# Rounding the next group's input in slots 0 to 3 of a memory group instead of slots 2 to 5

## The diff under test

For the groups 2 to 7 of the memory (preparations 3 to 8) the four pieces are rounded in slots 0, 1, 2 and 3 of the group before, not in slots 2, 3, 4 and 5, on ScalarE and VectorE alike. Preparations 0 to 2 and the last one (the own rows) keep their slots. The store to `u_kept` and the load of the next `stage_g` are issued in the slot after the fourth piece, as before, so two slots earlier; the load for preparation 3 stays where it was, since it follows preparation 2. The load for the own rows moves from slot 125 to slot 123.

```diff
-PREP_AT = {0: -2, 1: -2, 2: 10}
-for _n in range(3, len(PREPS)):
-    PREP_AT[_n] = T_ML + 8 * (_n - 2) + (2 if _n <= GROUPS else 1)
 PREP_PIECES = W_PIECES = 4
+PREP_SLOTS = {2: (10, 11, 12, 13)}
+for _n in [*range(3, GROUPS + 1), len(PREPS) - 1]:
+    PREP_SLOTS[_n] = [T_ML + 8 * (_n - 2) + at for at in ((0, 1, 2, 3) if _n <= GROUPS else (1, 2, 3, 4))]
...
         for n in [*range(3, GROUPS + 1), len(PREPS) - 1]:
-            stage_at.setdefault(PREP_AT[n - 1] + PREP_PIECES, []).append(n)
+            stage_at.setdefault(PREP_SLOTS[n - 1 if n <= GROUPS else GROUPS][-1] + (1 if n <= GROUPS else 8 * GROUPS), []).append(n)
         for n in range(1, GROUPS + 1):
-            store_at[9 if n == 1 else PREP_AT[n] + PREP_PIECES] = n
+            store_at[9 if n == 1 else PREP_SLOTS[n][-1] + 1] = n
...
-            for n, at in PREP_AT.items():
-                for piece in range(PREP_PIECES):
-                    if n > 0 and at + piece == t and not from_dram(n):
+            for n, slots in PREP_SLOTS.items():
+                for piece, at in enumerate(slots):
+                    if at == t:
                         prep_high(n, piece)
...
-            for n, at in PREP_AT.items():
-                for piece in range(PREP_PIECES):
-                    if n > 0 and at + piece == t and not from_dram(n):
+            for n, slots in PREP_SLOTS.items():
+                for piece, at in enumerate(slots):
+                    if at == t:
                         (prep_low_own if n == len(PREPS) - 1 else prep_low)(n, piece)
```

More of the change, by code:

```diff
@@ L213 @@
 PREPS = [("own_halo", 0)] + [("ml", g) for g in range(GROUPS)] + [("sb", g) for g in range(GROUPS)] + [("own", 0)]
-PREP_AT = {0: -2, 1: -2, 2: 10}
-for _n in range(3, len(PREPS)):
-    PREP_AT[_n] = T_ML + 8 * (_n - 2) + (2 if _n <= GROUPS else 1)
 PREP_PIECES = W_PIECES = 4
+PREP_SLOTS = {2: (10, 11, 12, 13)}
+for _n in [*range(3, GROUPS + 1), len(PREPS) - 1]:
+    PREP_SLOTS[_n] = [T_ML + 8 * (_n - 2) + at for at in ((0, 1, 2, 3) if _n <= GROUPS else (1, 2, 3, 4))]
 def prep_buffer(n):
     return (n - 1) % 2
-def from_dram(n):
-    return 1 + GROUPS <= n <= 2 * GROUPS
 def preps_made(n):
```

## The computation

```python
u = _rmsnorm(h, pre_norm_w[i])
proj = u @ w_in[i]
sb_q, sb_k, sb_v, sb_z, ml_q, ml_k, ml_v, ml_o, ml_z, ml_i, ml_f = _split_cols(proj)
y_sb = _stick_breaking_attention(sb_q, sb_k, sb_v)               # 8 heads x 64, blocks of 128 keys
y_sb = _head_rmsnorm(y_sb, sb_norm_w[i], SB_HEADS) * silu(sb_z)
ml_q, ml_k = split(silu(_causal_conv([ml_q, ml_k], ml_conv_w[i], ml_conv_b[i])))
y_ml = _mlstm_chunkwise(ml_q, ml_k, ml_v, ml_i + bias, ml_f + bias)   # 4 heads x 128
y_ml = _head_rmsnorm(sigmoid(ml_o) * y_ml, ml_norm_w[i], ML_HEADS) * silu(ml_z)
h = h + _rmsnorm(concat([y_sb, y_ml]) @ w_out[i], post_norm_w[i])
h = h + sigmoid(h @ ple_w_gate[i] + ple_b_gate[i]) * (p[i] @ ple_w_up[i])
```

## Where the time went without the edit

| | before |
|---|---|
| device time, median of 3 runs | 701.64 us |
| the profiled execution's own time | 701.58 us |
| its span (core 2, the slowest) | 700.0 us |
| TensorE busy | 647.8 us (93%) |
| VectorE busy | 518.9 us (74%) |
| ScalarE busy | 390.4 us (56%) |
| GpSimd busy | 91.5 us (13%) |
| chain that ended last | PE 49%, DVE 24%, issue 12%, DMA 6%, ACT 5% |

### Profiler output for the unedited kernel

How to read it: one execution, slowest core, us unless ns; L and a number is a source line. 1 busy time by engine, 2 the same in 40 slices (tenths; PEclk the granted TensorE clock), 3 DMA queues, 4 the chain that set the end, 5 groups by cost and what they waited for, 6 DMA issues and landing times.

```text
span 700.0 us, 16218 instructions; the slowest of 8 cores (693.0 to 700.0 us)
## 1 busy us (share of the span) xinstructions
PE 647.8 (93%) x4835; PEld 616.6 (88%) x4835; DVE 518.9 (74%) x1437; ACT 390.4 (56%) x839; POOL 91.5 (13%) x124
## 2 busy tenths in 40 slices
PE   3977799999999999988899999999999999999897
PEld 3977699989898999987889999999999999998897
DVE  3587988878878788788789888777565567668384
ACT  5487544444444545366367777666454456676651
POOL 1400111010101020101000011111100100033450
PEclk9999899999999999999999999999999999999999
DMA  8996456161614350845040404040405037635911
GB/s 244 299 302 231 164 139 202 41 214 29 211 32 132 111 181 12 283 129 182 1 121 1 121 1 122 2 122 1 122 1 181 1 94 191 163 95 179 307 44 61
DMA packets 21189, 88.74 MB, mean 127 GB/s; under 512 B 3376, under 2 KB 5808, under 8 KB 15344
## 3 DMA queue, kind: packets, MB, share of 16 engines
q1 hardware_dynamic: 21104, 87.70, 40.6%
HBM read 68.82 MB, written 17.83 MB: 124 GB/s over the span
## 4 chain that ended last, share of the span: by engine, by line
PE 49%; DVE 24%; issue 12%; DMA 6%; ACT 5%; DVEq 2%; SPq 1%; ACTq 0%; POOL 0%; POOLq 0%
PE proj L850 35%; DVE conv_out L1539 4%; DVE acc L1684 3%; DMA gate_raw<-w_tiles 3%; DVE w_lo L628 2%; DMA stage_g<-x_groups 2%; PE bank L991 2%; PE bank L968 2%; PE bank L933 2%; DVE pml L1669 2%; DVE w_lo L624 2%; DVE conv_in L1480 2%; DMA stage<-x_own_t 1%; ACT w_hi L1121 1%; PE bank L915 1%
## 5 line engine op out<-in xcount | busy, mean ns | idle before, releaser
L850 PE MATMUL proj<-w_hi,u_lo 128*128 128x256 f32 (+2 forms) x592 | 192.8, 326 | 4.2 <-ACT res L1174 3.5
L850 PE MATMUL proj<-w_lo,u_hi 128*128 128x256 f32 (+2 forms) x592 | 185.6, 313 | 0.0
L850 PE MATMUL proj<-w_hi,u_hi 128*128 128x256 f32 (+2 forms) x592 | 185.4, 313 | 0.0
L850 PE MATMUL proj<-u_hi,w_lo 128*128 128x256 f32 x512 | 149.0, 291 | 4.9 <-DVE conv_in L1480 3.0
L850 PE MATMUL proj<-u_lo,w_hi 128*128 128x256 f32 x512 | 145.3, 284 | 0.0
L850 PE MATMUL proj<-u_hi,w_hi 128*128 128x256 f32 x512 | 145.1, 283 | 0.0
L850 PEld LDWEIGHTS proj<-w_hi,u_lo 128*128 128x128 f32 x592 | 117.3, 198 | 9.6 <-issue 4.7
L850 PEld LDWEIGHTS proj<-w_hi,u_hi 128*128 128x128 f32 x592 | 116.7, 197 | 5.5
L850 PEld LDWEIGHTS proj<-w_lo,u_hi 128*128 128x128 f32 x592 | 117.2, 198 | 4.4
L850 PEld LDWEIGHTS proj<-u_hi,w_lo 128*128 128x128 f32 x512 | 98.7, 193 | 5.6 <-issue 5.5
L850 PEld LDWEIGHTS proj<-u_lo,w_hi 128*128 128x128 f32 x512 | 98.7, 193 | 0.1
(11 more groups left out here) (217 smaller groups left out, 1370.6 us busy)
## 6 DMA issues: line engine op xcount, KB each, us to landing
w_in<-w_tiles SPq DMA_DIRECT2D x46, 512.0 KB, 6.9
stage_g<-x_groups SPq DMA_DIRECT2D x8, 1024.0 KB, 7.6
x_in<-x_rows SPq DMA_DIRECT2D x16, 512.0 KB, 8.9
u_kept<-u_hi SPq DMA_DIRECT2D x8, 1024.0 KB, 8.9
u_kept<-u_lo SPq DMA_DIRECT2D x8, 1024.0 KB, 11.9
u_hi<-u_kept SPq DMA_DIRECT2D x8, 1024.0 KB, 6.1
u_lo<-u_kept SPq DMA_DIRECT2D x8, 1024.0 KB, 9.3
gate_raw<-w_tiles SPq DMA_DIRECT2D x4, 1024.0 KB, 18.7
```

Source lines behind the costliest of these rows:

```text
L850: mm = pe.matmul(o, stationary(a, k), moving(b, k), start=(k == 0 and i == 0), stop=(k == depth - 1 and i == 2))
```

## Timing with the edit

Run time went down by 0.77%.

The ratio of the changed kernel to the kernel before is 0.9923, with a 95% interval of 0.9895 to 0.9950; at 701.6 us that is 5.4 us less, so about 696.2 us (the interval is 3.5 to 7.4 us). The work is the same: 16,218 instructions in either trace.

What follows compares the result with a forecast made beforehand. Two engines were taken to share the memory groups' bound, with at most 8.5 us in TensorE's gaps. Five sixths of its 5.9 us wait for a_col, about 5 us: 701.6 - 5 = 696.6 us, range 693.0 to 701.3 us.

Steps and rivals of the forecast that it cites:

- TensorE's once-a-group wait for a_col: Slot 6: the gates' cumulative sum waits for a_col on VectorE, 5.9 us in 6 waits, about 1.0 us a group.
- two of the four remainders leaving VectorE's run in slots 4 and 5: Third and fourth pieces, about 0.60 us each: 1.2 us less VectorE work ahead of a_col in each of six groups.
- the 5.9 us of TensorE's wait: Cap on the gain: VectorE wins up to 7.2 us, but TensorE gives back only its 5.9 us wait for a_col.
- The forecast's sixth for a wait that comes back: Only five sixths of TensorE's 5.9 us counted, about 5 us, since part may return as another wait.
- one piece of 0.6 us fits into either: Slots 0 and 1: VectorE's pauses, each over 1 us a group, can each take one piece of 0.6 us.
- a mean of just over 1 us: VectorE's waits for ScalarE: 7.1 us in 6 for its values, 6.0 us in 6 for its exponentials.
- The forecast that ScalarE's roundings cost nothing: Slots 0 and 1: ScalarE itself waits for TensorE, 42.3 us in 24 waits, so its two roundings cost nothing.
- The forecast way to slower: Third group's load lands late, ScalarE stalls in slot 0; with gates pushed, about 705 us; slower by over 1%: 0.05.
- The other half of that way: Two new pieces in slots 0 and 1 push the gates' chain by some 0.5 us a group.

## Looking back

### Why the prediction was right, and where a step missed

**The cause.** It was forecast that TensorE's once-a-group wait for a_col, the gates' sums, is owed to VectorE, and that two of the four remainders leaving VectorE's run in slots 4 and 5 shorten it. That is what happened and it is the main cause of the gain: on core 3, which is read here, the wait went from 5.9 to 0.3 us between 100 and 300 us, and the seven groups from the first a_col to the last from 230.2 us (cores on which the granted clock did not fall) to 225.6 us. It is the turning of a_col through TensorE that waits, and not the gates' cumulative sum, as the forecast calls it; that sum comes a slot earlier. With these two remainders cut to one column in 256 in the old order, and nothing moved, the groups took 223.8 us and the kernel 0.986 of its time. With only ScalarE's rounding moved there was no gain (a ratio of 1.0003), and with the transfers put back to their old slots all of it stayed (0.988, 225.6 us).

**The size.** Forecast were 5 us and 696.6 us; the ratio of 0.9923 is 5.4 us, about 696.2 us. That these are so close is in part luck, since three things that the forecast did not have nearly cancel. It took the 5.9 us of TensorE's wait as the most that could be won; with the two remainders nearly taken away the seven groups took 223.8 us, 6.4 us less than the 230.2 us of the cores before on which the clock did not fall. The pieces took about 1.7 us of that back in their new slots, which leaves 4.6 us. And the kernel before lost 1.2 to 2.8 us more on four of its eight cores, where the clock granted to TensorE fell to 0.50 (1.2 GHz) soon after a wait for a_col; no core of the changed kernel from 2 to 7 shows that between 95 and 300 us. The forecast's sixth for a wait that comes back was borne out in kind: TensorE's wait for pml, the weighted scores, rose from 1.1 to 2.4 us.

**The step that missed: "one piece of 0.6 us fits into either" of the pauses of slots 0 and 1.** It fits in slot 1 and not in slot 0. In slot 0 the piece is not 0.6 us but 1.35 us: VectorE first waits 0.42 us for ScalarE's rounding, and the remainder then holds it for 0.93 us and not 0.60, with GpSimd at work beside it. The pause that was to take it up was forecast by a mean of just over 1 us; on core 3 it is 0.75 to 0.80 us in three of the six groups and 0.62, 1.06 and 1.70 us in the others, so 0.60 us would have fitted. Slot 0 of the kernel before on core 3, VectorE's timeline (start, duration, what, idle before it):

```profile
224.77 0.29 DVE L1559 CAST kml<-conv_out 128x256 fp32r<-128x256 f32 x1
225.81 0.22 DVE L1489 SCALAR_TENSOR_TENSOR gate_i<-proj,rstd_col,bias_if 128x4 f32<-128x4 f32 x1 [0.75 <-ACT vml L1139]
```

The same place in the changed kernel, core 3, one group earlier:

```profile
188.63 0.28 DVE L1554 CAST kml<-conv_out 128x256 fp32r<-128x256 f32 x1
189.34 1.01 DVE L1444 TENSOR_TENSOR u_lo<-stage_g,u_hi 128x512 fp32r<-128x512 f32 x1 [0.42 <-ACT u_hi L1093]
190.27 0.21 DVE L1484 SCALAR_TENSOR_TENSOR gate_i<-proj,rstd_col,bias_if 128x4 f32<-128x4 f32 x1
```

From the start of the rounding of kml (the keys) to gate_i (the input gates) it was 1.04 us and is 1.64 us: the gates start 0.60 us later in such a group. The forecast that ScalarE's roundings cost nothing missed too: there is the 0.42 us of waiting for them, and with ScalarE's roundings alone moved the seven groups took about 0.9 us more than before (231.0 to 231.5 us on cores without a fall of the clock).

In slot 1 the piece is free on the gates' path: from the last gate logarithm, which goes to ScalarE, to the use of its exponential VectorE needs 2.25 us before and 2.24 us after, since the wait for ScalarE there shrinks from 0.90 to 0.29 us. Core 3, before and then after:

```profile
229.12 0.16 DVE L1619 TENSOR_TENSOR exps<-m_state,m_top 128x8 f32<-128x8 f32 x1
...
231.37 0.43 DVE L1626 TENSOR_TENSOR picks<-exps,cst 128x256 f32<-128x256 f32 x1 [0.90 <-ACT exps L1209]
```

```profile
193.94 0.16 DVE L1614 TENSOR_TENSOR exps<-m_state,m_top 128x8 f32<-128x8 f32 x1
...
196.18 0.42 DVE L1621 TENSOR_TENSOR picks<-exps,cst 128x256 f32<-128x256 f32 x1 [0.29 <-ACT exps L1204]
```

What the missed step cost is bounded by the run with the two remainders nearly taken away: 225.55 - 223.82 by the medians of the cores, about 1.7 us over six groups. ScalarE's roundings, which that run leaves in their old slots, are in it.

**The forecast way to slower** was a late load for the third group. It did not come: on core 3 ScalarE's roundings for the third group wait for no load, and the only wait for a load of stage_g between 30 and 320 us is one of 1.7 us ahead of the second group's, where it was 1.8 us before.

**The other half of that way**, two pieces that push the gates' chain, is real: the gates start 0.60 us later in most groups. It shows in the time when more is put there: with all four pieces in slots 0 and 1 the kernel took 0.9993 of its time, the wait for a_col having become one of 5.9 us for pml.

**Left open**: how the 0.60 us a group in slot 0 become only 0.3 us a group in the time. Nothing was run that moves the piece of slot 0 alone. It is not shown either that the wait for a_col brings the falls of the clock. The five before, and four more with only ScalarE's rounding moved, all come 0.7 to 2.0 us after such a wait, and between 95 and 300 us none comes on cores 2 to 7 of the changed kernel, nor on the eight cores of it with the old transfers, nor on the eight with the two remainders nearly taken away. But on other cores of the kernel before the same waits were followed by no fall.

### What to carry to other kernels

Where an engine at 80% of its time makes the bottleneck engine wait, find the stretch of its program in which it never pauses, and move work that nobody needs soon out of that stretch; the total need not change. Size the pause that is to take the work up in one ordinary period, and the work as it will be in that place, with the hand-over from the other engine and with what runs beside it: here 0.75 us of pause met 1.35 us of work that had been put at 0.6. Move no more than the pauses hold: two pieces out of four won 5.4 us, four pieces in two pauses nothing. And look at the granted clock core by core before a difference of a few microseconds is put down to a wait.

### What the hardware showed that was not expected

A remainder beside GpSimd's work is slower, and so is GpSimd. All 32 remainders of the kernel before took 0.68 to 0.69 us, none of them next to GpSimd's subtraction for kml. GpSimd's timeline in slots 0 and 1 of the changed kernel, core 3 (start, duration, what), beside the remainders that start at 189.34 and 194.22 us:

```profile
189.06 0.73 POOL L1980 TENSOR_TENSOR kml<-conv_out,kml 128x256 fp32r<-128x256 f32 x1 [2.76 <-DVE kml L1554]
189.75 0.65 POOL L1962 TENSOR_TENSOR mean_sq<-mean_sq,eps_col 128x2 f32<-128x2 f32 x1
...
194.45 1.05 POOL L1980 TENSOR_TENSOR kml<-conv_out,kml 128x256 fp32r<-128x256 f32 x1 [2.87 <-DVE kml L1554]
```

The remainder that starts while GpSimd works takes 1.01 us; the addition of two columns that GpSimd begins during it takes 0.65 us instead of 0.19, and the subtraction that it begins during the remainder of slot 1 takes 1.05 us instead of 0.74. The same places of the kernel before on core 3:

```profile
225.20 0.73 POOL L1985 TENSOR_TENSOR kml<-conv_out,kml 128x256 fp32r<-128x256 f32 x1 [2.77 <-DVE kml L1559]
225.89 0.19 POOL L1967 TENSOR_TENSOR mean_sq<-mean_sq,eps_col 128x2 f32<-128x2 f32 x1
```

```profile
229.63 0.74 POOL L1985 TENSOR_TENSOR kml<-conv_out,kml 128x256 fp32r<-128x256 f32 x1 [2.37 <-DVE kml L1559]
```

So a piece put into a pause of one engine was lengthened by another engine that was busy there. The Trainium skill (SBUF — State Buffer, section "Who interferes with whom") has this as a rule: a VectorE instruction with two SBUF inputs contends with a GpSimd instruction that reads SBUF, and the one that comes second waits. The trace agrees: the remainder has two inputs in SBUF, and in each of these three encounters the later of the two is the one that is longer, by 0.3 to 0.5 us. That is the time for which the two would have overlapped, 0.45, 0.60 and 0.45 us, less 0.12 to 0.14 us. In the first of the six groups the overlap would have been only 0.32 us, and there the remainder takes 0.87 us, 0.19 us more. The profile shows all this as longer instructions and not as waits. No run here took GpSimd's work away from beside the remainder, so the mechanism is the page's and not shown by itself.

The other thing is of the clock. On core 1 of the profiled execution, with a granted clock of 0.90 in the mean between 100 and 310 us, TensorE is busy for 209.2 of 210 us, its waits are 0.6 us in all, and the seven groups take 234.2 us. There TensorE's own work sets the time, and little is left to win by relieving VectorE further. VectorE's order can still cost time at that clock: with all four pieces in slots 0 and 1, core 4, at 0.90 in the same stretch, waited 2.6 us and took 236.7 us for the seven groups. No trace here has the kernel before at that clock, so what the change gives there is not shown.
